# Forget-gate logits and key means dealt out over eight projection units each in a hybrid decoder layer

## The edit

The forget logits are cut into eight pieces of two tiles (16 matmuls each), ahead of units 25 to 32, each with its own semaphore step; the bias add gets a place of its own, `FA`, ahead of unit 33. The key means are cut into eight pieces of one head (14 matmuls each), ahead of units 35 to 42, and their copy-out gets the place `KC`, ahead of unit 43. The waits of the key means stand on the first piece alone, and ask for 14 rotated key tiles where they asked for 16 (the 7 blocks are tiles 0 to 13). `SP` moves from 35 to 36, `NG` from 37 to 38, `CU` from 38 to 41, `CD` from 41 to 42. All `G1` and `G2` move by two units.

```diff
-              32: [("FL",)], 35: [("SP",)], 37: [("NG",)], 38: [("CU",)], 40: [("KM",)], 41: [("CD",)]}
+              33: [("FA",)], 36: [("SP",)], 38: [("NG",)], 41: [("CU",)], 42: [("CD",)], 43: [("KC",)]}
+    for q_ in range(8):
+        BEFORE.setdefault(25 + q_, []).append(("FL", q_))
+        BEFORE.setdefault(35 + q_, []).append(("KM", q_))
     for i in range(8, NT):
-        n = mq_unit[i] + 10
+        n = mq_unit[i] + 12
...
             elif it[0] == "FL":
                 e.wait_ge(wfl_in, 16)
-                for i in range(NT):
+                for i in (2 * it[1], 2 * it[1] + 1):
...
             elif it[0] == "KM":
-                e.wait_ge(rope_sb, 16)
-                e.wait_ge(pads, 11)
-                e.wait_ge(fl_sb, 1)
-                for h in range(H):
-                    for n_ in range(7):
-                        for s_ in range(2):
-                            last = mm(pbank(6)[0:64, h * 8 + n_: h * 8 + n_ + 1], MK[:, 2 * n_ + s_, h, 0:64],
-                                      invc[:, 0:1], s_ == 0, s_ == 1)
+                h = it[1]
+                if h == 0:
+                    e.wait_ge(rope_sb, 14)
+                    e.wait_ge(pads, 11)
+                    e.wait_ge(fl_sb, 1)
+                for n_ in range(7):
+                    for s_ in range(2):
+                        last = mm(pbank(6)[0:64, h * 8 + n_: h * 8 + n_ + 1], MK[:, 2 * n_ + s_, h, 0:64],
+                                  invc[:, 0:1], s_ == 0, s_ == 1)
                 last.then_inc(km_ps, 1)
...
-            elif it[0] == "FL":
-                e.wait_ge(fl_ps, 1)
+            elif it[0] == "FA":
+                e.wait_ge(fl_ps, 8)
...
-            elif it[0] == "KM":
+            elif it[0] == "KC":
                 e.memset(kmT[0:64, :], 0.0).then_inc(km_sb, 1)
-                e.wait_ge(km_ps, 1)
+                e.wait_ge(km_ps, 8)
```

## The program it belongs to

```
proj = hn @ w_in
mq, mk, mv, fq, fk, fv, f_logit = jnp.split(proj, offs, axis=-1)
...
log_f = jax.nn.log_sigmoid((f_logit + b_forget).astype(jnp.float32))
cum = jnp.cumsum(log_f, axis=-1)
...
k_mean = jnp.mean(kb.astype(jnp.float32), axis=3)
gate = jnp.einsum('bhtd,bhnd->bhtn', q.astype(jnp.float32), k_mean)
```

## The kernel as it stood

| | us |
|---|---|
| runs shown, median of 3 | 1036.76 |
| lowest and highest of them | 1033.71 and 1154.01 |
| the profiled execution | 1033.8 |
| its span (slowest core, core 1) | 1032.2 |
| spans of its eight cores | 1026.2 to 1032.2 |

### Its profile

One profiled execution on the slowest core, in us unless ns is written; L12 is line 12 of the kernel. 1 busy time (PEld: TensorE's weight loads), 2 busy tenths in 40 slices (PEclk: granted clock), 3 DMA queues, 4 the chain that ended last, 5 costly groups with the idle time before them and its releaser, 6 DMA issues.

```text
span 1032.2 us, 21478 instructions; the slowest of 8 cores (1026.2 to 1032.2 us)
## 1 busy us (share of the span) xinstructions
PE 968.8 (94%) x7302; PEld 511.0 (50%) x7302; DVE 637.8 (62%) x962; ACT 551.6 (53%) x744; POOL 361.8 (35%) x496
## 2 busy tenths in 40 slices
PE   0599999999999999999999999999999999999998
PEld 0445554443666666666644444444444444444443
DVE  2367435787343333333378899965988469766985
ACT  3377335455999999999844554501454025502430
POOL 1034446733332325522249735310433003320330
PEclk9899989999999999999999999999999999999999
DMA  9984022010456662435643344210432104210226
GB/s 253 294 219 114 1 43 42 13 30 1 60 66 84 87 115 74 119 88 123 161 83 72 92 102 102 42 22 1 103 80 42 21 21 115 49 22 21 62 82 244
DMA packets 55001, 86.92 MB, mean 84 GB/s; under 512 B 36720, under 2 KB 36720, under 8 KB 53360
## 3 DMA queue, kind: packets, MB, share of 16 engines
q1 hardware_dynamic: 46544, 59.32, 19.9%
q0 software_dynamic: 8352, 26.23, 15.8%
HBM read 94.99 MB, written 8.39 MB: 100 GB/s over the span
## 4 chain that ended last, share of the span: by engine, by line
PE 76%; DVE 9%; issue 6%; DMA 5%; ACT 3%; SPq 0%; DVEq 0%; ACTq 0%; POOL 0%; POOLq 0%
PE psum L691 66%; PE psum L892 7%; DVE arena L1339 5%; DMA arena<-x 5%; DVE arena L1070 2%; PE psum L714 2%; ACT arena L1037 1%; PE psum L740 1%; ACT arena L1005 1%; DVE arena L1270 1%; DVE arena L1147 1%; ACT arena L978 1%; PE psum L798 0%; SPq L459 0%; SPq L457 0%
## 5 line engine op out<-in xcount | busy, mean ns | idle before, releaser
L691 PE MATMUL psum<-arena 128*128 128x512 bf16 (+9 forms) x4406 | 878.2, 348 | 45.5 <-DVE arena L1119 36.5
L691 PEld LDWEIGHTS psum<-arena 128*128 128x128 bf16 (+4 forms) x4406 | 373.3, 99 | 440.2 <-issue 73.7
L1037 ACT ACTIVATE arena<-psum 128x1024 bf16<-128x1024 f32 x272 | 251.4, 1089 | 4.6 <-PE psum L691 4.5
L1070 DVE TENSOR_TENSOR arena<-psum,arena 128x256 bf16<-128x256 f32 (+7 forms) x257 | 175.2, 695 | 120.2 <-PE psum L691 103.2
L1339 DVE SCALAR_TENSOR_TENSOR arena<-psum,arena 128x1023 f32<-128x1023 f32 (+1 forms) x176 | 224.4, 1280 | 29.7 <-ACT arena L1062 19.3
L685 POOL TENSOR_TENSOR arena<-arena 128x1024 bf16<-128x1024 f32 x44 | 107.9, 2452 | 302.6 <-ACT arena L1040 245.2
L1062 ACT ACTIVATE arena<-psum,arena 128x1024 f32<-128x1024 f32 x88 | 105.8, 1202 | 78.1 <-PE psum L691 63.1
L892 PEld LDWEIGHTS psum<-arena 128*128 128x128 bf16 x2176 | 96.2, 97 | 60.5 <-issue 22.5
L892 PE MATMUL psum<-arena 128*128 128x65 bf16 x2176 | 110.6, 194 | 14.4 <-DVE arena L1070 10.6
L1061 ACT ACTIVATE arena<-psum 128x2 f32<-128x2 f32 x44 | 7.5, 170 | 184.0 <-PE psum L691 176.7
L1260 DVE COPY arena<-psum 70x1024 bf16<-70x1024 bf16 (+1 forms) x60 | 41.3, 689 | 52.8 <-PE psum L714 51.1
(11 more groups left out here) (90 smaller groups left out, 453.0 us busy)
## 6 DMA issues: line engine op xcount, KB each, us to landing
arena<-x SPq DMA_DIRECT2D x32, 512.0 KB, 7.5
arena<-w_up POOLq DMA_DIRECT2D x22, 512.0 KB, 5.5
arena<-w_down SPq DMA_DIRECT2D x22, 512.0 KB, 4.1
arena<-w_ada SPq DMA_DIRECT2D x4, 2048.0 KB, 30.1
out<-arena SPq DMA_DIRECT2D x15, 512.0 KB, 2.7
arena<-w_ada POOLq DMA_DIRECT2D x28, 256.0 KB, 5.1
arena<-w_in POOLq DMA_DIRECT2D x6, 1024.0 KB, 9.1
arena<-w_out SPq DMA_DIRECT2D x8, 512.0 KB, 3.7
```

The costliest lines, as they stand in the source:

```text
L691: return e.matmul(out, lhsT=lhsT, rhs=rhs, start=start, stop=stop)
L1037: e.activation(out=pt[n % NPT], in_=psum[:, ((n + 2) % 3) * 1024:((n + 2) % 3) * 1024 + 1024], func=AF.Exp).then_inc(p_sb, 1)
L1070: return e.tensor_tensor(out=out, in0=in0, in1=in1, op=op)
```

## A guess before measuring

PE bounds the kernel by what it issues, waits for or runs at lower clock. Wait, falls and seams gave -3.9 us on the slowest core, -1.9 mean; halfway, -3, led to 1032.0 us, between 1030.8 and 1033.8; range 1028.3 to 1037.3.

## Timing with the edit

The edit hardly moved the run time (-0.29%).

The changed kernel is faster by 0.3%: 1033.27 us against 1034.95 us before (medians of 20 runs each), ratio of the runs 0.9971, 95% interval 0.9961 to 0.9981. That is 3.0 us of 1034.95, with 2.0 to 4.0 inside the interval. Four of the 20 runs of the changed kernel and one of the 20 before were over 1.5% slower than the fastest of their kernel, and the ratio leaves them out; the medians count them, which is why they lie only 1.7 us apart. Two more measurements of the same kernel, each taken later beside the kernel before, gave 0.9955 (0.9939 to 0.9971) and 0.9981 (0.9969 to 0.9992). In these two the eight cores' spans, averaged over the same runs as the ratios, fell by 3.1 us (1029.05 to 1025.93) and by 2.6 us (1028.90 to 1026.29). So the gain is real and small.

A forecast was written before the change was run, and what follows sets the result against it.

The forecast's parts named there:

- The wait: PE idle ahead of the running sums for DVE's sign change; claimed to go whole, -1.03 us on every core.
- the paragraph on moved work: Exp, Ln and other moves cost nothing; four key-mean pieces cover unit 34's bank, margin 2 us, without them -0.4 us.
- The new-wait rival: Unit 34's bank comes late because ACT loads two tables in a row; time 1032.8 us; chance 0.05.
- The fall behind the logits: PE's clock drop after the block of 128 forget-logit matmuls; removal saves 1.5 us on cores 0, 1 and 4.
- The fall behind the key means: Clock drop after 112 key-mean matmuls, on all eight cores; removal saves 1.4 us on six, 3.0 on cores 1 and 6.
- The seams: Going in and out of 14 more pieces between units: +1.5 us, logits 0.35 and key means 1.15; bounds +0.4 to +2.8.
- The rule on weight loads pulled ahead: Skill rule that PE's queue loads weights ahead of matmuls in flight; seams would be free, time 1.5 us below forecast.
- The rival of seams at 2.8 us: Seams between pieces and units cost their upper bound, 2.8 us instead of 1.5; time 1033.3 us; chance 0.10.
- The stretch: PE from last input transposes to first gate transposes, 22 units included: about 49.2 us; above 51 would show it wrong.
- Falls in other places: Rival: the clock drops anyway, elsewhere among the 18 units with small matmuls; 1035.0 to 1038.5 us; chance 0.12.
- A key-mean fall that stays: Rival: a core's clock still drops at the key means, short on all; about 1034.5 us; chance 0.05.
- The falls go, but not from the core that ends last: Rival: the last core saves only its wait and a short fall, -0.9 us; about 1034.1 us; chance 0.12.

## Looking back

### Why the prediction was right, and where it was off

**The total.** Forecast 1032.0 and a step of -3 us; measured 1033.27 and, by the ratio, a step of -3.0. That the step came out to the tenth is luck. It was halfway between the slowest core's -3.9 and the cores' mean of -1.9, and that mean was too small: in the stretch it is -2.5, and over whole spans -3.1 and -2.6 in two measurements. The slowest core's own step was 4.7 and 2.0 us in those two, to either side of the mean's. Of the mean of -2.5 the falls make -2.6 and all the rest +0.1, where the prediction had -2.4 and +0.5.

**The wait.** -1.03 us was counted "whole", because three units of PE work lie over the sign change. The wait did go, but this reason was neither enough nor needed: with the sums moved alone 0.90 us of waiting stayed, now for the bank of unit 34, and with the key means dealt out and the sums not moved there was no wait. The cover is the pieces of key means, which the paragraph on moved work named, for the bank alone. It gave the margin without them as -0.4 us; it measured -0.75. The new-wait rival, with its 0.8 us, is what a change without the pieces would have met.

**The fall behind the logits.** Priced at 1.5 us on three cores. Where it strikes it measured 1.5 to 1.6 us in the kernel before, 1.4 to 1.7 with the sums alone moved and 1.69 with the key means alone dealt out; these three profiles keep the block and have it on three, six and four of eight cores. The ten profiles that deal it out have it on none.

**The fall behind the key means.** Priced at 1.4 and 3.0 us; 1.67 and 3.24. The sum at full clock was 11.7 us and is 11.27, since two of its terms were too large. I took 3.8 for the 112 matmuls, where their spacing of 31 to 32 ns makes 3.5, and 0.8 for the running sums, which take 0.52 there; the 0.8 was read from no row. That it "struck all eight" held in the two profiles that keep both blocks and not in the one with the logits dealt out, where four cores were spared.

**The seams.** Forecast +1.5 us, in truth 7 x 0.195 = 1.4 for the key means and nothing for the logits; so the total was nearly right and the logits' 0.35 was wrong. It came from a misreading: the row at 120.01 is the second small matmul of its block, and the first starts at 119.98, 0.216 us behind the last big one, so that nothing is left of the 0.03 that was read there. The gate piece gave a good price for the key means, though its weights have 64 rows and 128 columns and not, as I took it, 64 columns. The rule on weight loads pulled ahead, which I weighed against the gate piece, fits the pieces with 128 rows and 128 or 72 columns, which have no seam, and failed for 64 columns or rows. The 0.37 us for semaphore steps did not show: seven of them went with the logits' pieces at no cost. The rival of seams at 2.8 us is out by the length of a piece, 0.63 us and not over 0.7. The total could not have told: that rival said 1033.3, closer to the measured median than my 1032.0.

**The stretch.** 49.2 us forecast, 48.58 measured. The running sums are the term that was most off. From their start to the next unit, a piece of key means between, PE's timeline on core 1 has

```profile
143.98 0.38 PE L694 MATMUL psum<-arena 128*128 128x128 f32 x2
...
145.06 0.39 PE L694 MATMUL psum<-arena 128*128 128x512 bf16 x1
```

that is 1.08 us with the piece's 0.63 in it, so 0.45 and not 0.8 (0.52 behind the wait, so it is not the wait that made them long). The logits (3.2 for 3.3) and the key means (3.5 for 3.8) make up the rest.

**The other rivals.** Falls in other places: none in the stretch in any of the nine profiles that deal both out. A key-mean fall that stays: none. The falls go, but not from the core that ends last: out, since the stretch is the same on all eight cores and core 1, slowest before, has lost both. The two cores that end last now, 2 and 4, have mean clocks of 0.993 and 0.995 with 1.00 in the stretch, so theirs fell elsewhere.

### What to carry to other kernels

An unbroken run of tiny matmuls can lose the clock for what stands behind it, and whether it does differs from core to core and from run to run; compare a stretch over all cores before pricing it, and get the clean length from a core that was spared. When a wait on the critical engine is removed, ask what it was covering: here another, 0.9 us long, came to light, and only filler between the right units hid it. With that filler in place the work that waited need not have moved at all. Before dealing work out, read what one piece costs between its neighbours, for each shape of weights: here a piece with 64 weight columns or rows pays a seam and one with 128 or 72 columns does not. Wider weights took 2.3 us off the stretch, more than the 1.2 that fewer pieces gave.

### What the runs showed of the hardware that was not expected

Loading 128 weight columns instead of 64 made small matmuls faster: 25 ns apart instead of 31 to 32, and 0.195 us less for each piece of them between 128x512 matmuls. The same kind of seam stands at weights of 64 rows and 128 columns (0.16 to 0.18 us) and is missing at 72 columns (0.45 us for eight transposes, which is their spacing alone). Unbroken blocks of 112 tiny matmuls at full clock, some 3.5 us, were followed by 1.2 GHz on all cores in two executions and on half of them in a third, and blocks of 128, some 3.2 us, on three, six and four of eight; blocks of 64 and 56, with units between, by none on 16 of 16 core profiles.
